# Output layer of grouped attention: eight native float32 tiles, or eight tiles of three rounded products

**Profile.** How to read it: one execution, slowest core, us unless ns; L and a number is a source line. 1 busy time by engine, 2 the same in 40 slices (tenths; PEclk the granted TensorE clock), 3 DMA queues, 4 the chain that set the end, 5 groups by cost and what they waited for, 6 DMA issues and landing times.

```text
span 2418.7 us, 39041 instructions
## 1 busy us (share of the span) xinstructions
PE 2278.0 (94%) x15742; PEld 1953.7 (81%) x15742; DVE 1474.1 (61%) x2327; ACT 913.7 (38%) x1437; POOL 45.3 (2%) x45
## 2 busy tenths in 40 slices
PE   6999899999999989999999979999999999898997
PEld 3643578888757579999998967789989999687997
DVE  4579564444436746566666884476676675736665
ACT  3122532222222624443344343353354353325433
POOL 0000000000003000000001100000000000000000
PEclk9999899999999999999999998999999999999999
DMA  7667222222212045545554310345545553233553
GB/s 293 243 235 282 93 72 95 95 96 96 88 63 95 9 139 181 184 157 192 182 182 140 128 40 29 105 156 182 182 151 183 183 163 122 70 131 114 183 182 114
DMA packets 93987, 340.44 MB, mean 141 GB/s; under 512 B 10272, under 2 KB 12448, under 8 KB 93600
## 3 DMA queue, kind: packets, MB, share of 16 engines
q1 hardware_dynamic: 92528, 333.42, 40.9%
q10 hardware_dynamic: 1328, 5.21, 0.6%
HBM read 337.54 MB, written 1.05 MB: 140 GB/s over the span
## 4 chain that ended last, share of the span: by engine, by line
PE 88%; DVE 6%; ACT 3%; DMA 1%; issue 1%; POOL 0%; POOLq 0%; SPq 0%; DVEq 0%; ACTq 0%
PE ps L516 20%; PE ps L517 20%; PE ps L518 20%; PE ps L687 2%; PE ps L494 2%; PE ps L878 2%; PE ps L621 2%; PE ps L528 1%; DMA ring<-weights 1%; PE ps L892 1%; PE ps L766 1%; PE ps L529 1%; PE ps L1138 1%; PE ps L539 1%; DVE WS L1922 1%
## 5 line engine op out<-in xcount | busy, mean ns | idle before, releaser
L1922 DVE TENSOR_TENSOR WS<-ring,WS 128x1024 fp32r<-128x1024 f32 x463 | 568.2, 1230 | 393.5 <-ACT WS L1413 392.3
L1413 ACT CAST WS<-ring 128x1024 fp32r<-128x1024 f32 x463 | 482.0, 1044 | 587.5 <-PE ps L518 527.4
L516 PE MATMUL ps<-HS,WS 128*128 128x256 f32 x1888 | 537.6, 285 | 6.9 <-DVE WS L1922 6.9
L517 PE MATMUL ps<-HS,WS 128*128 128x256 f32 x1888 | 535.0, 283 | 0.0
L518 PE MATMUL ps<-HS,WS 128*128 128x256 f32 x1888 | 534.9, 283 | 0.0
L516 PEld LDWEIGHTS ps<-HS,WS 128*128 128x128 f32 x1888 | 363.2, 192 | 9.2 <-DVE WS L1922 8.2
L517 PEld LDWEIGHTS ps<-HS,WS 128*128 128x128 f32 x1888 | 363.2, 192 | 1.0 <-issue 1.0
L518 PEld LDWEIGHTS ps<-HS,WS 128*128 128x128 f32 x1888 | 363.2, 192 | 0.0
L516 PE MATMUL ps<-HTS,WS 128*128 128x256 f32 x960 | 273.1, 284 | 4.5 <-DVE HTS L2001 3.7
L517 PE MATMUL ps<-HTS,WS 128*128 128x256 f32 x960 | 272.3, 284 | 0.0
L518 PE MATMUL ps<-HTS,WS 128*128 128x256 f32 x960 | 272.3, 284 | 0.0
(11 more groups left out here) (394 smaller groups left out, 3233.7 us busy)
## 6 DMA issues: line engine op xcount, KB each, us to landing
ring<-weights SPq DMA_DIRECT2D x633, 512.0 KB, 3.3
X<-xs ACTq DMA_DIRECT2D x1, 2048.0 KB, 8.6
con<-const ACTq DMA_DIRECT2D x1, 2016.0 KB, 9.4
X<-mem ACTq DMA_DIRECT2D x1, 1024.0 KB, 6.2
y<-X SPq DMA_DIRECT2D x4, 256.0 KB, 2.1
vecs<-vec SPq DMA_DIRECT2D x1, 311.5 KB, 7.2
con<-const SPq DMA_DIRECT2D x1, 130.0 KB, 8.4
```

Of the source, the lines that this page charges most:

```text
L516: pe.matmul(dst, w[0][:, cut], upper, start=first, stop=False, skip_group_check=True)
L517: pe.matmul(dst, w[0][:, cut], lower, start=False, stop=False, skip_group_check=True)
L1413: act.copy(WS[:, split % HALVES, 0, :], ring[:, panel % RING, :]).then_inc(uppers_ready, 1)
L1922: dve.tensor_tensor(WS[:, split % HALVES, 1, :], ring[:, panel % RING, :], WS[:, split % HALVES, 0, :].bitcast(F32), ALU.subtract).then_in ...
```

**Timings so far.**

- median of 3 runs: 2426.54 us (2424.87 to 2426.76)
- the profiled execution: 2420.83 us
- its span, first to last instruction: 2418.7 us
- TensorE busy: 2278.0 us, 94% of the span
- VectorE busy: 1474.1 us, 61%
- ScalarE busy: 913.7 us, 38%
- granted TensorE clock, mean: 0.976 of 2.4 GHz
- attention pairs to the output layer's first matmul: 789.8 to 844.9 us
- output layer to the start of its last gated add: 844.9 to 872.8 us

**Reference program.**

```python
def softmax_attend(q, k, v):
    s = jnp.einsum('bkgqd,bkld->bkgql', q, k).astype(jnp.float32) * (q.shape[-1] ** -0.5)
    p = jax.nn.softmax(s, axis=-1).astype(v.dtype)
    return jnp.einsum('bkgql,bkld->bkgqd', p, v)

    ol = merge_heads(blocked_attend(ql, k_all, v_all)) @ w_o
    xl = xl + mod_l[2][:, None, :] * ol
    hl = modulate(rms_norm(xl, norm2_g[i]), mod_l[3], mod_l[4])
    xl = xl + mod_l[5][:, None, :] * sq_relu_mlp(hl, w_ff1[i], w_ff2[i])
```

**Patch.** The output layer becomes a split stage. The heads are no longer copied to `GO`: at every odd step ScalarE rounds the tile out of PSUM into `HS2[:, 0]` (`gqa_u`), behind its exponentials of that step, and VectorE subtracts it from PSUM into `HS2[:, 1]` (still named `gqa_o`), which now waits for ScalarE too. ScalarE rounds the first three panels of `w_o` at steps 6, 8 and 10, VectorE makes their lower halves at steps 7, 9 and 11. In the output layer each tile's 16 native records become 24 matmuls, and ahead of each square and each gated add stands the split of a later panel: the remaining five of `w_o`, then the first three of `mlp1`, whose third lower half stays behind the last add.

```diff
--- before.py
+++ after.py
@@ -857,12 +857,10 @@
             pe.wait_ge(pool_done, at("pool", "kq_cos7"))
             pe.wait_ge(act_done, at("act", "memrms"))
             paired_attention()
+            split_section("wo", KT)
             for j in range(KT):
-                if j >= 2:
-                    pe.wait_ge(dve_done, at("dve", f"wo_{j - 2}"))
-                else:
-                    pe.wait_ge(dve_done, at("dve", "gqa_o15"))
-                feature_tile(ps[:, j % 2, 0:T], lambda k: GO[:, k, :], panel(), name=f"wo_{j}")
+                pe.wait_ge(dve_done, at("dve", f"wo_{j - 2}" if j >= 2 else "gqa_o15"))
+                split_tile(ps[:, j % 2, 0:T], f"wo_{j}")
             folded_sums("n3", T)
             hidden_loop("mlp1", FF1_TILES, 1)
 
@@ -1634,7 +1632,7 @@
                 s.step(act.copy(PT[:, w % 2, 0:L], ps[:, 4 + w % 2, 0:L]).then_inc(act_done, 1), f"{tag}_pt{w}")
 
             n_pairs = len(GQA_PAIRS)
-            for p in range(n_pairs + 3):
+            for p in range(n_pairs + 4):
                 w = p - 2
                 if 0 <= w < n_pairs:
                     act.wait_ge(pe_done, at("pe", f"gqa_t{w}"))
@@ -1647,9 +1645,24 @@
                     for x in range(2):
                         s.step(act.activation(PR2[:, p % 3, x, :], ps[:, 2 * (p % 2) + x, :], ACT.Exp, bias=AS2[:, p, x, 0:1],
                                               scale=64 ** -0.5, accum_out=AS2[:, p, x, 1:2]).then_inc(act_done, 1), f"gqa_exp{p}")
-            mod_norm("n3", 1, 1, (1,), ("dve", "wo_{}"), None, shift=False,
-                     before=lambda k: upper("mlp1", k - KT + HALVES) if k >= KT - HALVES else None)
-            input_uppers("mlp1", lambda k: H[:, k, LAT], "n3g{}_1", None, mlp_shift(1, 1))
+                if p in (6, 8, 10):
+                    upper("wo", p // 2 - 3)
+                w = p - 4
+                if w >= 0 and w % 2:
+                    j = w // 2
+                    act.wait_ge(pe_done, at("pe", f"gqa_pv{w}"))
+                    s.step(act.copy(HS2[:, 0, j, :], ps[:, 6 + j % 2, 0:T]).then_inc(act_done, 1), f"gqa_u{w}")
+            def output_upper(j):
+
+                if j + HALVES < KT:
+                    upper("wo", j + HALVES)
+                elif j < KT - 1:
+                    upper("mlp1", j + HALVES - KT)
+
+            squares("n3", lambda k: X[:, k, LAT], lambda k: H[:, k, LAT], KT, ("dve", "wo_{}"), output_upper)
+            upper("mlp1", 2)
+            rms("n3", T, D)
+            input_uppers("mlp1", lambda k: H[:, k, LAT], "n3g{}_1", "wo_7", mlp_shift(1, 1))
             hidden_act("mlp1", FF1_TILES, 1, ACT.Relu, "f0")
 
             HL = lambda k: H[:, k, LAT]
@@ -2227,13 +2240,26 @@
                 if w >= 0 and w % 2:
                     j = w // 2
                     dve.wait_ge(pe_done, at("pe", f"gqa_pv{w}"))
-                    s.step(dve.tensor_copy(GO[:, j, :], ps[:, 6 + j % 2, 0:T]).then_inc(dve_done, 1), f"gqa_o{w}")
+                    dve.wait_ge(act_done, at("act", f"gqa_u{w}"))
+                    s.step(dve.tensor_tensor(HS2[:, 1, j, :], ps[:, 6 + j % 2, 0:T], HS2[:, 0, j, :].bitcast(F32),
+                                             ALU.subtract).then_inc(dve_done, 1), f"gqa_o{w}")
+                if p in (7, 9, 11):
+                    lower("wo", (p - 7) // 2)
+            def output_lower(j):
+
+                if j + HALVES < KT:
+                    lower("wo", j + HALVES)
+                else:
+                    lower("mlp1", j + HALVES - KT)
+
             for j in range(KT):
-                dve.wait_ge(natives_done, at("native", f"wo_{j}"))
+                if j < KT - 1:
+                    output_lower(j)
+                dve.wait_ge(splits_used, at("split", f"wo_{j}"))
                 gated_add(ps[:, j % 2, 0:T], mod(1, 2, j, 1), j, 1, f"wo_{j}")
                 if 2 <= j < KT - 1:
                     fold_square("n3", j - 1, T)
-            first_lowers("mlp1")
+            output_lower(KT - 1)
             mod_norm("n3", 3, (1,))
             s.base("mlp1.acc_free")
             input_lowers("mlp1", lambda k: H[:, k, LAT], lambda k: mod(1, 3, k, 1))
```

**Forecast.** TensorE bounds the kernel, just ahead of VectorE and ScalarE in the attention. Attention 8.7 us later less 4.24 gained in the output layer gives 4.5 more: 2431.0 us from 2426.54; own range 2429.5 to 2433, wider 2427.5 to 2436.0.

**Effect.** The kernel needs nearly the same time, 0.19% more.

The kernel after takes 2428.4 us (median of 20 runs, 2422.94 to 2432.65), the kernel before 2424.8 on the same chips (20 runs). The ratio is 1.0019, 95% interval 1.0012 to 1.0026: slower by 4.6 us (2.9 to 6.3). The prediction had said 4.5.

A forecast was written before the change was run, and what follows sets the result against it.

The forecast's parts named there:

- T(5), T(7), T(9): Attention: transposes of odd pairs 5, 7, 9 on TensorE start late by 0.91, 3.21 and 5.51 us.
- sum at the reciprocal: Norm behind the output layer: 8.7 us lost in the attention less 4.24 gained in the output layer, 4.5 us later.
- The loop: Attention, over two pairs: transposes, copies, exponentials, rounding, subtraction, maxima, multiplications; 6.74 us where two periods took 6.21.
- The price without a row: Rounding to float32r from PSUM on ScalarE: taken as 0.39 us, between 0.3 and 0.59.
- The turn of the loop without extra work: Attention, two pairs without norm tile, lower half or rounded panel: 6.74 us, 0.53 more than two periods now.
- A rounded panel in the loop: Attention, p = 6, 8, 10: ScalarE's panel rounding ends after the copies of transposes could have started, adding 0.24 us.
- its loop's pace: Output layer: square, rounding, lower half and add take 3.07 us a tile, slower than TensorE's 2.87.
- From the reciprocal on nothing differs: After the reciprocal of the norm behind the output layer, the kernel runs as before, with no further gain or loss.
- Rival 1: Attention: idle times lower TensorE's clock, half-speed transposes cost 4.4 us more over four long loops, 2435.4; chance 0.13.
- the forecast's own signs of being wrong: Pairs still 3.1 apart after p = 5, granted clock under 1.00 in attention, or ScalarE waiting for an output-layer transfer.
- Rivals 2 and 3: Attention absorbs the rounding wait, 2422.7 us, chance 0.12; the same with output layer at TensorE's pace, 2421.3, chance 0.05.
- the 2.21 us row: Profile row: after 2.21 us of TensorE idling the clock stood at 1.00, cited against idle times lowering it.

The follow-up runs named there:

- the last four experiments: Kernel after with lower halves made twice, output layer reordered, or all three moves; kernel before with third mlp1 lower half moved: 1.0020, 1.0013, 0.9975, 0.9986.
- the run with both moves: Kernel after, with the rounding first in its step and VectorE's first three lower halves moved to its idle time late in the attention: ratio 0.9984.
- the fastest version: Kernel after with rounding first, lower halves late, output-layer adds before lower halves and third mlp1 panel behind the norm: ratio 0.9975, 6.1 us faster than before.

**Why the prediction was right.**

Point by point, late against before, from the first scores of each trace:

| | forecast | measured after |
|---|---|---|
| T(5), T(7), T(9) | 0.91, 3.21, 5.51 | 0.95, 3.20, 5.44 |
| T(11), T(13), T(15) | 7.42, 7.95, 8.29 | 7.29, 7.86, 8.25 |
| output layer's first matmul | 8.7 | 8.75 |
| first matmul to last add | 24.43 | 24.44 |
| first matmul to the reciprocal | 27.50 | 27.48 |
| sum at the reciprocal | 4.5 | 4.49 |

- The loop closes where the forecast put it: the moves of `gqa_u` alone and of the lower halves alone each give back what the sum gave them, and the wait alone costs time in the old kernel.
- The absolute forecast, 2431.0, is 2.6 above the measured 2428.4, which also lies under the forecast's own range (2429.5 to 2433): before takes 2424.8 on these chips and not the 2426.54 it started from. The step from one kernel to the other is what came out.
- The price without a row, the rounding from PSUM to float32r, is 0.37 to 0.40 (taken: 0.39); the subtraction is 0.42 as the copy was.
- The turn of the loop without extra work was taken as 6.74 and is 6.78. The wait alone shows that the terms from the earlier trace rows add up 0.07 too low per turn. A rounded panel in the loop was taken as 0.24 and cost 0.15 (6.93 against 6.78, with the lower halves late). Such errors of opposite sign partly cancel, so that the sum agrees to 0.01 us is luck; that each turn agrees to 0.1 is not.
- The output layer runs at its loop's pace, 3.04 a tile (taken: 3.07), and not at TensorE's. Here too two errors cancel: the first add starts at 5.46 and not at 5.28 (5.76 less its 0.48), and the six turns behind it are 0.03 shorter each.
- "From the reciprocal on nothing differs" was not quite so. TensorE idled 4.36 us before its first MLP matmul, not 4.80, and at half the clock it then issued 18 of the first matmuls of line 528 and 529, in place of 24. Up to the next norm's reciprocal, 291 us after the first scores, the difference between the two traces has shrunk from 4.49 to 3.73; further on it moves between 1.0 and 5.4 and ends at 5.40, as stretches at half the clock fall at different places. That is one execution of each, and the same count is 14 to 28 in the other runs; whether it belongs to the change isn't settled, and the timed ratio can't tell 3.7 from 4.5 or 5.4. In the run with both moves and the fastest version the half-clock stretches from 480 us after the first scores on fall where before's do, and there their leads stay put to the end: 3.17 and 5.20 at 550 us, 3.17 and 5.15 at the end.
- **Rival 1**, the clock in the attention, came true in its mechanism and not in its price. A granted clock under 1.00 in the attention was one of the forecast's own signs of being wrong; it came, without the time that was tied to it. After two idle times of 2.17 us the clock fell: values at 831.74 and scores at 833.50 took 1.83 and 2.02 us in place of 1.09 and 1.13, and the windows of TensorE (busy, granted clock, DMA) show the level around them:

```profile
827.00:831.70 4.70, 2.53 (x22) 1.00 0.32 113
831.80:835.40 3.60, 3.60 (x21) 0.53 0.02 5
835.50:850.00 14.50, 13.59 (x134) 1.00 0.11 36
```

  It cost nothing at the odd pairs, since these lie beside VectorE's path: T(10) starts 4.74 after T(9) and not 3.11, but the turn up to T(11) took 8.06, forecast 8.12 at full clock. The forecast that this rival would cost 4.4 had assumed that the slow stretch meets the transposes, the only work of TensorE in the loop. With the lower halves doubled it did once, and cost 0.89.
- **Rivals 2 and 3**, the wait absorbed, fell with VectorE's 1.3 to 1.6 us of standing still at the odd steps.

**What to carry to other kernels.**

Where several engines run a loop in a fixed order, ask of every new wait what stands ahead of the awaited instruction on its own engine: a 0.4 us rounding placed behind 1.5 us of exponentials cost 6.4 us over eight tiles with the work it dragged along, compared with the same rounding placed ahead of them; the bare wait cost 2.9. Busy shares don't show this; follow the chain once round the loop and compare it with the period. Once a stage's bound is taken away, work out the next loop too: here add, square, rounding and lower half took 1.1 us back, and putting each result that TensorE waits for ahead of the preparation for later tiles returned it.

**What the runs showed of the hardware.**

The same idle time of TensorE doesn't always have the same effect on its clock. At the attention's start every kernel here idles 2.21 us after its first scores, by the same code. In seven of the ten profiled executions full speed was kept, among them; in three the next instructions ran at half of it, as in the fastest version:

```profile
795.12 1.92 PE L832 MATMUL ps<-arena 64*128 64x512 f32 x4 [2.21 <-ACT arena L1651]
796.97 1.93 PE L842 MATMUL ps<-con,arena 128*128 128x128 f32 x8
798.83 1.13 PE L832 MATMUL ps<-arena 64*128 64x512 f32 x4
...
795.10:798.80 3.70, 3.68 (x12) 0.54 0.00 0
```

The last row is a window of TensorE: 0.54 is the granted clock, nearly all of it at the 1.2 GHz level. The price is 0.79 us, since part of it is hidden. In the prediction the 2.21 us row stood against the clock rival; one execution was too little for that. The section "HAM oscillation — how this bites in real kernels" of the Trainium skill's page "TensorE: Matmul & The Clock Gate" sets out that waits for transfers between short groups of matmuls throttle the array again, and the section that the prediction named describes a swing from short idle times. The kernel after and the one with doubled lower halves agree with the latter: no transfer is waited for there, and TensorE idled 2.17 and 3.32 us.

The time of an execution goes with its mean granted clock. The 35 runs of before beside the last four experiments span 13.4 us; their medians are 2426.2 at 0.973 (5 runs), 2423.9 at 0.975 (5), 2420.4 at 0.977 (3) and 2414.4 at 0.980 (2). Since the chip may grant two sets of runs a different clock, a difference of a few us is read better at an equal one; but the clock is recorded only to 0.001, no run sets it, and a change may move it too.
